# Differential attention: ScalarE copies all transposed probabilities, and makes both exponentials of the next unit first

## The diff under test

VectorE's copy of the four first tiles goes to ScalarE, as `first_tiles`. In the step of unit u ScalarE makes both exponentials of unit u+1, then the first and the later tiles of unit u, then the output of u-1; before it made the first exponential of u+1, the later tiles of u-1, the output of u-2, and the second exponential. VectorE keeps maxima and differences in the order they had. TensorE's program is not touched.

```diff
+        def first_tiles(u):
+            b = full(act, ("tA", u))
+            if u >= 2:
+                full(act, ("pv", u - 2))
+            act.activation(probT[u % 2][:, 0:4, :], ps[:, b, :].rearrange("p (t q) -> p t q", t=4), ACT.Copy).then_inc(S("probT_a"), 1)
+
...
         for u in range(len(pairs)):
             if u < last:
                 exps(u + 1, 0)
-            if u:
-                later_tiles(u - 1)
-            if u >= 2:
-                outputs(u - 2)
-            if u < last:
                 exps(u + 1, 1)
+                first_tiles(u)
+                later_tiles(u)
+            if u and u < last:
+                outputs(u - 1)
...
         act.activation(root_first[:, :], c("eps"), ACT.Sqrt)
+        first_tiles(last)
         later_tiles(last)
         outputs(last - 1)
         outputs(last)
...
             difference(u)
             if u + 1 < len(pairs):
                 maximum(2 * u + 3)
-            if u >= 2:
-                full(dve, ("pv", u - 2))
-            b = full(dve, ("tA", u))
-            dve.tensor_copy(probT[u % 2][:, 0:4, :], ps[:, b, :].rearrange("p (t q) -> p t q", t=4)).then_inc(S("probT_a"), 1)
             if u + 2 < len(pairs):
                 maximum(2 * u + 4)
```

## The computation

```python
def one_block(qb):                       # 128 queries, 2 components of 64
    s = jnp.einsum('bhqcd,bhkcd->bhcqk', qb, k_all).astype(jnp.float32) * (DIFF_DH ** -0.5)
    p = jax.nn.softmax(s, axis=-1)
    a = (p[:, :, 0] - lam * p[:, :, 1]).astype(v_all.dtype)
    return jnp.einsum('bhqk,bhkd->bhqd', a, v_all)
o = lax.map(one_block, q_blocks)         # 4 heads x 4 blocks = 16 units
```

## The kernel as it stood

| what | value |
|---|---|
| median of 3 runs | 2110.55 us (2108.54 to 2113.11) |
| profiled execution | 2112.95 us, span 2111.0 us |
| busy over the span | TensorE 1997.0 us, VectorE 941.1, ScalarE 737.9 |
| busy in 325 to 335 us | TensorE 9.53 us of 10, VectorE 9.59, ScalarE 6.88; granted clock 1.00 |
| busy in 285 to 295 us | TensorE 7.78 us of 10, VectorE 7.15, ScalarE 7.02; granted clock 0.83 |
| difference of the probabilities, line 1135 | 16 times, 1.02 us each, starting from 282.9 to 345.1 us |
| accumulator read behind an exponential | 0.193 us |
| ScalarE's copy of an output, 128 columns, line 1052 | 0.276 us |
| the two small VectorE operations ahead of the difference | 0.154 and 0.250 us |

### Its profile

How to read it: one execution, slowest core, us unless ns; L and a number is a source line. 1 busy time by engine, 2 the same in 40 slices (tenths; PEclk the granted TensorE clock), 3 DMA queues, 4 the chain that set the end, 5 groups by cost and what they waited for, 6 DMA issues and landing times.

```text
span 2111.0 us, 25872 instructions
## 1 busy us (share of the span) xinstructions
PE 1997.0 (95%) x10132; PEld 1598.9 (76%) x10136; DVE 941.1 (45%) x1361; ACT 737.9 (35%) x1203; POOL 705.5 (33%) x296
## 2 busy tenths in 40 slices
PE   6999988888999999999999999888999989999998
PEld 3788756777888888788888877755876778888886
DVE  2551577754444430434443334666776532222102
ACT  3423355433222221422222134536256433222212
POOL 1322100323444444334444433310421334444442
PEclk8999998879999999999999999999999999999999
DMA  8661110002344452334445522200211222322321
GB/s 328 216 251 50 41 60 1 21 31 100 133 146 149 157 182 90 111 120 139 146 156 182 189 66 90 70 30 21 90 57 35 80 81 80 100 94 94 100 89 60
DMA packets 60126, 223.61 MB, mean 106 GB/s; under 512 B 6800, under 2 KB 7056, under 8 KB 58256
## 3 DMA queue, kind: packets, MB, share of 16 engines
q1 hardware_dynamic: 59472, 220.13, 30.4%
q10 hardware_dynamic: 576, 2.43, 0.3%
HBM read 220.43 MB, written 2.10 MB: 105 GB/s over the span
## 4 chain that ended last, share of the span: by engine, by line
PE 84%; DVE 9%; ACT 3%; issue 2%; DMA 1%; SPq 0%; DVEq 0%; ACTq 0%
PE ps L425 72%; PE ps L564 2%; DVE hl L630 2%; DVE t L638 1%; DMA raw<-stream 1%; PE ps L979 1%; DVE neg_max L1124 1%; PE ps L2299 1%; PE ps L2128 1%; PE ps L2290 0%; PE ps L2320 0%; PE ps L998 0%; PE ps L2150 0%; PE ps L901 0%; PE ps L2308 0%
## 5 line engine op out<-in xcount | busy, mean ns | idle before, releaser
L1745 POOL TENSOR_TENSOR w_lo<-raw,w_hi 128x1024 fp32r<-128x1024 f32 x276 | 666.2, 2414 | 1322.8 <-ACT w_hi L438 719.2
L425 PE MATMUL ps<-hh,w_hi 128*128 128x512 f32 (+1 forms) x1512 | 604.1, 400 | 29.3 <-DVE hl L630 20.3
L425 PE MATMUL ps<-hh,w_lo 128*128 128x512 f32 (+1 forms) x1512 | 594.2, 393 | 0.0
L425 PE MATMUL ps<-hl,w_hi 128*128 128x512 f32 (+1 forms) x1512 | 594.2, 393 | 0.0
L425 PEld LDWEIGHTS ps<-hh,w_hi 128*128 128x128 f32 (+1 forms) x1512 | 286.8, 190 | 103.6 <-issue 32.0
L425 PEld LDWEIGHTS ps<-hh,w_lo 128*128 128x128 f32 (+1 forms) x1512 | 286.5, 189 | 62.1
L425 PEld LDWEIGHTS ps<-hl,w_hi 128*128 128x128 f32 (+1 forms) x1512 | 287.0, 190 | 57.5
L1718 ACT ACTIVATE w_hi<-raw 128x1024 fp32r<-128x1024 f32 x126 | 133.7, 1061 | 472.1 <-PE ps L425 472.1
L491 DVE SCALAR_TENSOR_TENSOR mod_raw<-mod_raw,cond_ada 128x1024 f32<-128x1024 f32 x72 | 116.6, 1621 | 249.3 <-DMA mod_raw<-late 249.3
L425 PE MATMUL ps<-act_hi,w_hi 128*128 (+1 forms) x528 | 209.3, 396 | 0.0
L425 PE MATMUL ps<-act_lo,w_hi 128*128 (+1 forms) x528 | 209.3, 396 | 0.0
(11 more groups left out here) (417 smaller groups left out, 2352.6 us busy)
## 6 DMA issues: line engine op xcount, KB each, us to landing
raw<-stream SPq DMA_DIRECT2D x284, 512.0 KB, 3.4
mod_raw<-late SPq DMA_DIRECT2D x72, 512.0 KB, 4.5
early_raw<-early SPq DMA_DIRECT2D x32, 512.0 KB, 5.7
mod_w<-mod_w SPq DMA_DIRECT2D x8, 1024.0 KB, 14.7
xT<-xT SPq DMA_DIRECT2D x2, 1024.0 KB, 14.7
xT<-xT ACTq DMA_DIRECT2D x2, 1024.0 KB, 6.0
out<-fin SPq DMA_DIRECT2D x8, 256.0 KB, 2.2
csta<-csta SPq DMA_DIRECT2D x1, 1344.0 KB, 20.8
```

The costliest lines, as they stand in the source:

```text
L425: mm = pe.matmul(out, w, r, start=first and i == 0, stop=last and i == 2)
L1745: pool.tensor_tensor(lo[:, :], raw[n % RING][:, :], hi[:, :].bitcast(F32), ALU.subtract)\
```

## A guess before measuring

A loop of waits was taken to set the pace, at 4.4 to 4.5 us a unit after the change. About 0.6 us over fifteen units, 9 us, plus early units: 2110.55 + 9.5 = 2120 us, range 2115 to 2128.

## On the chip

The kernel now needs 0.62% more time.

The changed kernel takes 2125.33 us (median of 5 runs, 2122.46 to 2130.11), the kernel before 2113.11 us (median of 5 runs, 2108.54 to 2114.71). The ratio is 1.0062 with a 95% interval of 1.0051 to 1.0072: slower by 12.2 us between the medians.

A forecast was written before the change was run, and what follows sets the result against it.

The forecast's parts named there:

- the loop of the kernel before: Waits per unit through scores, odd maximum, VectorE's copy and later transposes: 3.6 us, just under the 3.82 us seen, hardly any slack.
- The forecast of the loss: Each unit of this stage loses about 0.6 us; about fifteen repeat, 9 us in all.
- ScalarE having room: VectorE and TensorE are close to full and ScalarE has room, so moving the copy only looks free.
- The way to the other side: Copy and transposes overlap the maxima, leaving only TensorE's 3.7 us a unit: saves 0.1 us a unit, ends at 2108.5 us.
- The loop's length: After the change, scores, maximum, exponential, ScalarE's copy, two transposes and hand-overs take 4.4 to 4.5 us a unit.
- the two later transposes: TensorE's transposes between ScalarE's copy and the next scores: 0.22 us in the new loop.
- The other terms: New loop: scores 1.50, maximum 0.95, exponential about 1.0, copy 0.57 with some 0.05 hidden, hand-overs 0.2 to 0.3 us.
- the early units: ScalarE's decay and weight-split work there costs a similar delay as before, perhaps 1 us more.
- the high side: TensorE's longer gaps could lower its granted clock, as in the early units; the range reaches 2128 us.
- the forecast's own 9.5 us: Total loss that the forecast added to the time of the kernel before, 2110.55 us.
- the starting point: Time of the kernel before from which the forecast summed: 2110.55 us.

## Review

### Why the forecast held, and where its sum was short

**The main cause.** Each unit waits in a closed loop: scores, odd maximum, odd exponential, copy of the first tiles, two later transposes, next scores. The later transposes use the bank that the copy reads, and in TensorE's program the next scores stand behind them. Before, VectorE's copy stood behind the odd maximum only; the change put ScalarE's copy behind the odd exponential as well. A unit went from 3.81 to 4.55 us. With the copy moved ahead of that exponential, still on ScalarE, a unit took 3.79 us and the kernel 2114.8 us. With the copy left where the change puts it and only the later transposes moved to another bank, it took 3.75 us and the kernel 2114.43 us. With the new order but the copy on VectorE it took 3.79 us and 2113.56 us. The kernel before took 2112.65 us beside these three; the changed kernel took 2125.33 us beside 2113.11 us.

**What set the pace before.** The forecast put the loop of the kernel before (scores, odd maximum, VectorE's copy, later transposes, scores) at 3.6 us, a little under the 3.8 us of a unit, so almost the pace. The trace of the kernel before has a longer chain there, which takes in two units (start us, us, what):

```profile
331.85 1.34 PE ps L998 x12
...
334.93 0.78 DVE neg_max L1124
335.70 0.10 issue
335.80 0.68 DVE probT L1150
336.49 0.86 DVE neg_max L1124
337.35 0.08 DVE inv L1130
...
337.46 0.23 DVE inv L1132
...
337.71 1.03 DVE prob L1135
338.74 0.11 issue
```

It runs through TensorE's first transposes, values, later transposes and scores (0.63 + 1.34 + 0.22 + 1.50 = 3.69 us), then through VectorE's odd maximum, copy, next maximum and difference (3.66 us), with some 0.28 us of hand-overs: 7.63 us, or 3.82 us a unit. So the short loop was not the pace before. The forecast of the loss did not need that, since it took the 3.82 us as measured.

**ScalarE having room was no argument, as forecast.** ScalarE is busy 6.73 us of 10 in 325 to 335 us. The Trainium skill says in "Perfetto Trace Analysis", section "Optimizing Scalar/DVE Operations", that where VectorE is saturated, moving some of its work to ScalarE may make sense. Here VectorE was busy 9.59 us of 10 in the kernel before, the move made the unit 0.74 us longer, and with the copy ahead of the odd exponential in ScalarE's order it came out even, 3.79 us a unit.

**The way to the other side.** The forecast gave as the strongest counter-case that only TensorE's 3.7 us a unit remains, which would save 0.1 us a unit. That is about what the kernel with the later transposes in another bank shows in its regular units, 3.75 us instead of 3.81, though it took 2114.43 us in all and so gained nothing. In the changed kernel the loop, at 4.55 us, is longer.

**The loop's length was set a little short.** The forecast was 4.4 to 4.5 us; it is 4.55 us. The term that was mis-sized is the two later transposes: 0.22 us on the chain before, where they ran right behind other matmuls, but 0.44 us after a wait. The other terms held: scores 1.50 us, maximum 0.97 for 0.95, exponential with its read 0.99 for 1.0, copy 0.50 on the chain for 0.57 less 0.05, hand-overs about 0.15 for 0.2 to 0.3.

**The number of units and the early ones.** The forecast took 0.6 us for fifteen intervals, 9 us, and perhaps 1 us for the early units. From the first difference of probabilities to the last (one a unit) it is 62.20 us before and 72.76 us after, 10.56 us more or 0.70 us an interval. Of that the last eight give 36.37 - 30.47 = 5.90 us and the first seven 36.39 - 31.73 = 4.66 us. The first difference started 1.26 us earlier in the trace after, since the first scores took 1.54 us on its chain and 2.91 us before (granted clock in 275 to 285 us 0.98 and 0.83). So the stage ends 10.56 - 1.26 = 9.30 us later, nearly all of the 9.5 us between the two spans.

The head start is not the change's doing: it lies ahead of the first copy. It was given back at once, as TensorE ran at the lower of its two levels, 1.2 GHz, for part of 285 to 295 us (mean granted clock 0.68, before 0.83): the first transposes and the values took 1.04 and 2.25 us on the chain there, against 0.63 and 1.34 us in a unit at full clock. The kernel with the copy ahead of the exponential had the same head start (281.68 us), and its first seven intervals took 33.07 us, also more than the 31.73 before, though its last difference started at 345.10 us beside 345.09. So the early units lost about 4.66 - 1.26 = 3.40 us, where the forecast had seven times 0.6 and 1 us more, 5.2 us, and the regular units lost 0.74 us each instead of 0.6. That the traced executions differ by the forecast's own 9.5 us is in part luck: these two errors go against each other.

**TensorE's clock did not fall in the regular units.** The forecast let longer gaps lower it on the high side. With TensorE busy 8.28 to 8.62 us of 10, the granted clock in 325 to 345 us stayed at 1.00.

**What stays open.** The forecast was 2120 us and the median is 2125.33. Of these 5.3 us, 2.6 lie in the starting point: the kernel before has a median of 2113.11 us over five runs, and the forecast started from 2110.55 over three. For the rest, the medians differ by 12.2 us, the two traced executions by 9.5 us. The traced execution of the changed kernel was the fastest of its five; the slowest, 2130.11 us, had a mean granted clock of 0.968 instead of 0.971. That suggests, but does not show, where the last 2.7 us come from.

### What to carry to other kernels

Before an operation moves to an engine with room, follow what waits for it and what it will stand behind on the new engine: it waits there for everything ahead of it in that engine's program, and whatever shares its buffer waits too. If the path closes into a loop, add the loop's terms and compare with the busiest engine's work for a unit; the pace is at least the longer of the two. Here the loop's 4.4 to 4.5 us by forecast became 4.55 us. Where the two are close, a longer path can set the pace, as in the kernel before: 3.82 us against 3.6 and 3.7. Take a term's length from a row where it starts after a wait if it will do so on the new path.

### What the runs showed of the hardware

Not expected: a tiny VectorE operation was held up for as long as GpSimd was at work. It is the second small operation of the difference, one element in each partition, that comes next to ScalarE's weight splits and GpSimd's work on them. The timeline of the kernel after (start us, us, engine, line):

```profile
309.86 4.65 POOL L1747 TENSOR_TENSOR w_lo<-raw,w_hi 128x1024 fp32r<-128x1024 f32 x2 [56.85 <-ACT w_hi L438]
312.52 0.17 DVE L1136 RECIPROCAL inv<-diff_total 128x1 f32<-128x1 f32 x1 [1.59 <-ACT prob L1040]
312.73 1.80 DVE L1138 SCALAR_TENSOR_TENSOR inv<-diff_total,lam,inv 128x1 f32<-128x1 f32 x1
```

The same of the kernel before:

```profile
305.28 1.02 DVE L1135 SCALAR_TENSOR_TENSOR prob<-prob,inv 128x768 f32<-128x768 f32 x1
305.56 5.25 POOL L1745 TENSOR_TENSOR w_lo<-raw,w_hi 128x1024 fp32r<-128x1024 f32 x2 [52.67 <-ACT w_hi L438]
...
309.94 0.15 DVE L1130 RECIPROCAL inv<-diff_total 128x1 f32<-128x1 f32 x1
310.12 0.70 DVE L1132 SCALAR_TENSOR_TENSOR inv<-diff_total,lam,inv 128x1 f32<-128x1 f32 x1
```

The operation takes 0.22 us otherwise. After, it took 1.80 us and ended at 314.53 us, when GpSimd's pair ended (314.51); before, 0.70 us, ending at 310.82 beside 310.81. The reciprocal ahead of it, with one tensor input, was not held. Before, GpSimd's first operation began while a VectorE operation with two tensor inputs ran, and its pair took 5.25 us instead of 4.65. In the kernel with the copy ahead of the exponential the operation took 1.32 us, in the one with the new order alone 1.83 us and in the one with another bank 1.81 us; each time it ended within 0.02 us of GpSimd's pair, which took 4.66 to 4.68 us.

The 1.1 us by which this operation took longer after than before are not 1.1 us of the change's loss. By estimate the hold set the changed kernel back about 0.5 us: the scores of that unit started at 313.40 us, and a maximum starts 1.59 us behind them in a regular unit (322.99 to 324.58), so it could have started at 314.99 us, and it started at 315.50. In the kernel before, TensorE stood idle for 0.53 us until the difference behind the held operation was done, so the 0.48 us of hold cost about as much there. And with the new order alone, where it was held for 1.83 us, the first seven intervals took 31.63 us, no more than the 31.73 before.

The Trainium skill states in "SBUF — State Buffer", section "Summary: rules for kernel authors", that when a VectorE operation has two SBUF inputs while a GpSimd operation reads SBUF, the second to issue is blocked until the first finishes. These rows agree, in both directions: 1.80 us for 0.22 us on VectorE, and 5.25 us for 4.65 us on GpSimd.
